# Adding weighted expert results to a DRAM accumulator by indirect transfers

### Which function is being tuned?

```python
x = layer_norm(ALPHA * h + mix, ln1_g[l], ln1_b[l])          # x1, 2048 x 1024 f32
# hierarchical_moe: top-1 of 4 groups, top-2 of 8 experts in it
wts = pg_sel[:, None] * topv / jnp.sum(topv, -1, keepdims=True)
eid = (gsel[:, None] * EXPERTS_PER_GROUP + topi).reshape(-1)
order = jnp.argsort(eid); tok = order // TOP_K
hgu = lax.ragged_dot(xt[tok], w_gate_up, sizes)
g, u = jnp.split(hgu, 2, axis=-1)
ys = lax.ragged_dot(jax.nn.silu(g) * u, w_down, sizes)
ys = ys * wts.reshape(-1)[order][:, None]
out = jnp.zeros((t, dm)).at[tok].add(ys)
x = layer_norm(ALPHA * x + out, ln2_g[l], ln2_b[l])          # the output
```

### Which lines change?

The merge stage stores each tile of x1 a second time, to `acc`. The slot table holds a token number and a weight (divided by ALPHA) for each slot; an unused slot points to one of 128 spare rows behind the tokens, with weight 0. In the expert stage VectorE multiplies the result by the slot's weight while it copies it out, and GpSimd adds the 128 rows to `acc` by an indirect accumulating transfer; the plain `ys` stores and the zero stores are gone. The last stage loads `acc`, normalises (with EPS divided by ALPHA squared) and stores, in a new loop with one tile buffer of four slots and all transfers on SyncE.

```diff
 # merge stage
                     act.dma_start(x1[bass.ts(t - 2, P), :], y[:, u, :]).then_inc(stored[u], 16)
+                    act.dma_start(acc[bass.ts(t - 2, P), :], y[:, u, :]).then_inc(stored[u], 16)
 # route stage
-            sp.wait_ge(consts, 7)
-            sp.dma_start(slot_token.rearrange("(t p) n -> t (p n)", p=P), zero[:]).then_inc(zeroed, 16)
+            sp.wait_ge(consts, 8)
+            sp.dma_start(x1_pad, zero[:]).then_inc(zeroed, 16)
+
+            sp.wait_ge(spared, 2)
+            sp.dma_start(slot_pair.rearrange("(t p) n -> t (p n)", p=P), spare[:].rearrange("t p n -> t (p n)")).then_inc(zeroed, 16)
...
-                    pool.indirect_dma_start(out=slot_token, out_offset=bass.IndirectOffsetOnAxis(ap=slots[:, c, t:t + 1], axis=0),
-                                            in_=tok[:, t:t + 1], in_offset=None).then_inc(scattered, 16)
+                    pool.indirect_dma_start(out=slot_pair, out_offset=bass.IndirectOffsetOnAxis(ap=slots[:, c, t:t + 1], axis=0),
+                                            in_=pair[:, t, c, :], in_offset=None).then_inc(scattered, 16)
 # expert stage
-            with sp.Fori(n, MAXT + 1) as g:
-                sp.dma_start(ys[bass.ts(g, P), :], zero[:]).then_inc(rest, 16)
...
+            def add_rows(g):
+
+                pool.wait_ge(y_out, g + 2)
+                settled(pool, passed)
+                nc.gpsimd.tensor_copy(idx_out[:], idx[:, bass.ds(g, 1)]).then_inc(picked_out, 1)
+                pool.wait_ge(picked_out, g + 1)
+                settled(pool, passed)
+                pool.indirect_dma_start(out=acc, out_offset=bass.IndirectOffsetOnAxis(ap=idx_out[:, 0:1], axis=0),
+                                        in_=yo[:], in_offset=None, compute_op=ALU.add).then_inc(added, 16)
...
                 pool.wait_ge(x_turned, 2 * b0 + 2)
                 gather(b0 + 1)
+                if not first:
+                    add_rows(b0 - 1)
...
-                dve.wait_ge(stored, 16 * (g + 1))
-                nc.vector.tensor_scalar(yo[:], py[:], 1.0, None, ALU.mult).then_inc(y_out, 1)
+                dve.wait_ge(added, 16 * (g + 1))
+                nc.vector.tensor_scalar(yo[:], py[:], weight[:, bass.ds(g, 1)], None, ALU.mult).then_inc(y_out, 1)
 # last stage, new loops (NB = 4, NT = 16)
+            def load(t):
+                sp.dma_start(z[:, t % NB, :], acc[t * P:(t + 1) * P, :]).then_inc(loaded[t % NB], 16)
+
+            def store(t):
+                sp.wait_ge(finished, t + 1)
+                sp.dma_start(out[0, t * P:(t + 1) * P, :], z[:, t % NB, :]).then_inc(stored[t % NB], 16)
+
+            for t in range(NB):
+                load(t)
             for src, dst in ((ln_g, gam), (ln_b, bet)):
                 sp.dma_start(dst[:], src.to_broadcast([P, D])).then_inc(vec_in, 16)
+            for t in range(NT):
+                store(t)
+                if t >= 1 and t + NB - 1 < NT:
+
+                    sp.wait_ge(stored[(t - 1) % NB], 16 * ((t - 1) // NB + 1))
+                    load(t + NB - 1)
...
+            for t in range(NT + 2):
+                if t < NT:
+                    count(t)
+                if 1 <= t <= NT:
+                    invert(t - 1)
+                if t < NT:
+                    average(t)
+                if t >= 2:
+                    times_gamma(t - 2)
```

More of the change, by code:

```diff
@@ L1184, in _, with merge_phase @@
                     copied_blocks = [j for j, c in scores_at[n] if c == groups[j] - 1]
-def merge_phase(nc, ident, w_hi, w_lo, oa, ob, gates, x, subln_g, ln_g, ln_b, x1):
+def merge_phase(nc, ident, w_hi, w_lo, oa, ob, gates, x, subln_g, ln_g, ln_b, x1, acc):
     KA, KB = A_Q // P, B_V // P
@@ L1324, in _ @@
             for u in range(2):
-                act.sem_inc(stored[u], 16)
+                act.sem_inc(stored[u], 32)
             def root(t):
@@ L1353, in _ @@
             for u in range(2):
-                act.wait_ge(stored[u], 16 * (NT // 2 + 1))
+                act.wait_ge(stored[u], 32 * (NT // 2 + 1))
         @block.gpsimd
@@ L1401, in norm @@
                 dve.wait_ge(xin_in[u], 16 * (k + 1))
-                dve.wait_ge(stored[u], 16 * (k + 1))
+                dve.wait_ge(stored[u], 32 * (k + 1))
                 nc.vector.scalar_tensor_tensor(y[:, u, :], xin[:, u, :], ALPHA, psw[:], ALU.mult, ALU.add).then_inc(y_done, 1)
@@ L1436, in _, with route_phase @@
             over_steps(dve, step)
-def route_phase(nc, ident, x1, w_group, b_group, w_router, b_router, slots, wts, bounds, slot_token, raw, load_raw):
+def route_phase(nc, ident, x1, w_group, b_group, w_router, b_router, bounds, slot_pair, x1_pad, raw, load_raw):
     NL = NG + NE
@@ L1460, in route_phase @@
         desc_i, desc = ph.sb("desc_i", [P, EPG], I32), ph.sb("desc", [P, EPG])
-        tok_i, tok = ph.sb("tok_i", [P, NT], I32), ph.sb("tok", [P, NT])
-        zero = ph.sb("zero", [MAXT + 1, P])
+        tok_i, pair = ph.sb("tok_i", [P, NT], I32), ph.sb("pair", [P, NT, 2, 2])
+        spare_i, spare = ph.sb("spare_i", [MAXT + 1, P], I32), ph.sb("spare", [MAXT + 1, P, 2])
+        zero = ph.sb("zero", [P, D])
+        slots = ph.sb("slots", [P, 2, NT], I32)
         gm, km, z, pg, m1, m2, e2, rr = (ph.sb(n, [P, NT, 1]) for n in ("gm", "km", "z", "pg", "m1", "m2", "e2", "rr"))
@@ L1481, in route_phase @@
         chain, exp_in, exp_out, counted, zeroed, scattered = (ph.sem(n) for n in ("chain", "exp_in", "exp_out", "counted", "zeroed", "scattered"))
-        placed, raw_in = ph.sem("placed"), ph.sem("raw_in")
+        placed, raw_in, spared = ph.sem("placed"), ph.sem("raw_in"), ph.sem("spared")
         block = ph.block()
@@ L1515, in _ @@
             nc.gpsimd.memset(zero[:], 0.0).then_inc(consts, 1)
+            nc.gpsimd.iota(spare_i[:], [[1, P]], base=SEQ, channel_multiplier=0).then_inc(consts, 1)
             nc.gpsimd.memset(fold[:], 0.0).then_inc(fold_step, 1)
@@ L1521, in _ @@
                                         pattern=[[-1, NL]], channel_multiplier=1).then_inc(fold_step, 1)
-            pool.wait_ge(zeroed, 16)
+            pool.wait_ge(zeroed, 32)
             pool.wait_ge(placed, 1)
@@ L1612, in _ @@
             dve.sem_inc(logits, 1)
+            dve.wait_ge(consts, 8)
+            nc.vector.memset(spare[:, :, 1], 0.0).then_inc(spared, 1)
+            nc.vector.tensor_copy(spare[:, :, 0], spare_i[:]).then_inc(spared, 1)
             dve.wait_ge(split, 1)
@@ L1642, in _ @@
             tt, ts, red = nc.vector.tensor_tensor, nc.vector.tensor_scalar, nc.vector.tensor_reduce
-            dve.wait_ge(consts, 7)
             link(nc.vector.tensor_copy(desc[:], desc_i[:]))
-            link(nc.vector.tensor_copy(tok[:], tok_i[:]))
+            link(nc.vector.tensor_copy(pair[:, :, 0, 0], tok_i[:]))
+            link(nc.vector.tensor_copy(pair[:, :, 1, 0], tok_i[:]))
             def first_of_best(vals, best, key, sel, n):
@@ L1677, in _ @@
             link(nc.vector.reciprocal(pg[:], z[:]))
-            link(ts(rr[:], e2[:], 1.0, None, ALU.add))
+            link(ts(rr[:], e2[:], 1.0, ALPHA, ALU.add, ALU.mult))
             link(nc.vector.reciprocal(rr[:], rr[:]))
-            link(tt(wts[:, 0, :].unsqueeze(2), pg[:], rr[:], ALU.mult))
-            link(tt(wts[:, 1, :].unsqueeze(2), wts[:, 0, :].unsqueeze(2), e2[:], ALU.mult))
+            link(tt(pair[:, :, 0, 1:2], pg[:], rr[:], ALU.mult))
+            link(tt(pair[:, :, 1, 1:2], pair[:, :, 0, 1:2], e2[:], ALU.mult))
             dve.wait_ge(product, NBATCH + 1)
@@ L1698, in _, with expert_phase @@
             nc.vector.tensor_copy(slots[:], slot_f[:]).then_inc(placed, 1)
-def expert_phase(nc, ident, x1, slot_token, bounds, raw, load_raw, ys):
+def expert_phase(nc, ident, x1, slot_pair, bounds, raw, load_raw, acc):
     EARLY = 4
@@ L1726, in expert_phase @@
         yo = ph.sb("yo", [P, D])
-        zero = ph.sb("zero", [P, D])
-        tab = ph.sb("tab", [MAXT + 1, P])
+        tab = ph.sb("tab", [MAXT + 1, P, 2])
         idx = ph.sb("idx", [P, MAXT + 1], I32)
-        idx1 = ph.sb("idx1", [P, 1], I32)
+        weight = ph.sb("weight", [P, MAXT + 1])
+        idx_in = ph.sb("idx_in", [P, 1], I32)
+        idx_out = ph.sb("idx_out", [P, 1], I32)
         p_gate, p_up = ph.ps("p_gate", [P, FF]), [ph.ps(f"p_up{p}", [P, BANK]) for p in range(PIECES)]
@@ L1740, in expert_phase, with tiles @@
             ph.sem(n) for n in ("gate_done", "up_done", "silu_done", "h_done", "h_turned", "h_hi", "h_lo"))
-        down_done, y_out, stored = ph.sem("down_done"), ph.sem("y_out"), ph.sem("stored")
-        zeroed, rest = ph.sem("zeroed"), ph.sem("rest")
+        down_done, y_out, added, picked_out = ph.sem("down_done"), ph.sem("y_out"), ph.sem("added"), ph.sem("picked_out")
+        zeroed = ph.sem("zeroed")
         block = ph.block()
-        def tiles(eng, e):
-            b0 = eng.value_load(bounds[0:1, bass.ds(e, 1)], min_val=0, max_val=MAXT - 1)
+        def tiles(eng, e, least=0):
+            b0 = eng.value_load(bounds[0:1, bass.ds(e, 1)], min_val=least, max_val=MAXT - 1)
```

(159 more changed lines are left out.)

23 lines of the change are left out of this document (2 added, 21 removed).

### What does the profiler show before the change?

One profiled execution on the slowest core, in us unless ns is written; L12 is line 12 of the kernel. 1 busy time (PEld: TensorE's weight loads), 2 busy tenths in 40 slices (PEclk: granted clock), 3 DMA queues, 4 the chain that ended last, 5 costly groups with the idle time before them and its releaser, 6 DMA issues. The chain is left out here.

```text
span 3278.1 us, 48413 instructions
## 1 busy us (share of the span) xinstructions
PE 2736.7 (83%) x14667; PEld 2331.9 (71%) x14668; DVE 1652.1 (50%) x3041; ACT 1140.1 (35%) x1832; POOL 793.0 (24%) x629
## 2 busy tenths in 40 slices
PE   2999996999868987789889998528999999999910
PEld 1888885888656766679778886317888888888810
DVE  5233333111168987745444453426565556666568
ACT  2111112111145655444311110215465455556522
POOL 2111110000011111123213233053343233324346
PEclk9999998999979998967699999759999999999965
DMA  4444434322245224055333331528687577768566
GB/s 148 144 144 144 144 132 170 128 89 90 85 104 112 59 62 111 13 147 139 96 128 114 109 114 43 185 99 331 247 307 284 215 284 282 288 235 314 212 217 219
DMA packets 254031, 531.85 MB, mean 162 GB/s; under 512 B 38800, under 2 KB 133264, under 8 KB 247696
## 3 DMA queue, kind: packets, MB, share of 16 engines
q1 hardware_dynamic: 166752, 386.92, 34.8%
q10 hardware_dynamic: 70032, 88.61, 7.5%
q0 software_dynamic: 17184, 55.60, 5.3%
HBM read 400.98 MB, written 130.07 MB: 162 GB/s over the span
## 5 line engine op out<-in xcount | busy, mean ns | idle before, releaser
L1769 DVE TENSOR_TENSOR e_wl<-rw_raw,e_wh 128x1024 fp32r<-128x1024 f32 (+1 forms) x288 | 370.0, 1329 | 45.6 <-ACT e_wh L1915 45.6
L1915 ACT ACTIVATE e_wh<-rw_raw 128x1024 fp32r<-128x1024 f32 (+1 forms) x384 | 377.8, 1053 | 15.8 <-DMA rw_raw<-w_gate_up 11.8
L1769 POOL TENSOR_TENSOR e_wl<-rw_raw,e_wh 128x1024 f32 (+1 forms) x96 | 234.5, 2470 | 298.3 <-ACT e_wh L1915 298.2
L301 PE MATMUL j_pg<-qkv_w_hi,j_xh 128*128 128x512 f32 (+1 forms) x640 | 242.4, 379 | 1.5 <-DVE j_xl L419 1.5
L303 PE MATMUL j_pg<-qkv_w_lo,j_xh 128*128 128x512 f32 (+1 forms) x640 | 237.3, 371 | 0.0
L302 PE MATMUL j_pg<-qkv_w_hi,j_xl 128*128 128x512 f32 (+1 forms) x640 | 236.4, 369 | 0.0
L1864 PE MATMUL e_p_up<-e_wh,e_xh 128*128 128x256 f32 (+1 forms) x784 | 225.4, 287 | 0.0
L1866 PE MATMUL e_p_up<-e_wl,e_xh 128*128 128x256 f32 (+1 forms) x784 | 221.7, 283 | 0.0
L1865 PE MATMUL e_p_up<-e_wh,e_xl 128*128 128x256 f32 (+1 forms) x784 | 221.6, 283 | 0.0
L1118 DVE TENSOR_SCALAR_CACHE_REDUCE b_sc<-b_s 128x512 f32<-128x512 f32 (+3 forms) x320 | 179.2, 605 | 31.3 <-issue 22.8
L1037 PE MATMUL b_o<-b_vhl,b_th 128*128 128x256 f32 x544 | 156.6, 349 | 37.3 <-DVE b_tl L1157 21.5
(11 more groups left out here) (319 smaller groups left out, 7238.1 us busy)
## 6 DMA issues: line engine op xcount, KB each, us to landing
rw_raw<-w_gate_up SPq DMA_DIRECT2D x256, 512.0 KB, 6.8
rw_raw<-w_down SPq DMA_DIRECT2D x128, 512.0 KB, 7.9
ys<-e_yo ACTq DMA_DIRECT2D x49, 512.0 KB, 7.5
gates<-g_out ACTq DMA_DIRECT2D x16, 1024.0 KB, 4.8
m_gt<-gates SPq DMA_DIRECT2D x16, 1024.0 KB
qk_hi<-j_qkh ACTq DMA_DIRECT2D x16, 832.0 KB, 4.5
qk_lo<-j_qkl ACTq DMA_DIRECT2D x16, 832.0 KB, 6.9
p_raw<-w_in SPq DMA_DIRECT2D x8, 1152.0 KB, 7.8
```

Of the source, the lines that this page charges most:

```text
L301: nc.tensor.matmul(out, xh[:, u, ks], w_hi[:, k, cs], start=(k == 0), stop=False)
L1769: (nc.gpsimd if done is w_lo_pool else nc.vector).tensor_tensor(wl[:, slot(e, s), :], raw[:, s:s + 1, :], f(wh[:, slot(e, s), :]), ALU.sub ...
L1915: nc.scalar.activation(wh[:, slot(e, s), :], raw[:, s:s + 1, :], ACT.Copy).then_inc(w_hi, 1)
```

### How fast was the old version?

| what | us |
|---|---|
| median of 3 runs | 3284.62 (3274.95 to 3290.21) |
| profiled execution, its time / its span | 3279.65 / 3278.1 |
| TensorE busy | 2736.7 (83%) |
| VectorE busy | 1652.1 (50%) |
| GpSimd busy | 793.0 (24%) |
| `ys` store from issue to landing, median of 49 | 7.5 |
| `ys` row gather `o_y` from issue to landing, median of 32 | 5.1 |
| x1 store `x<-m_y` to landing, min / median / max of 16 | 2.6 / 7.0 / 8.1 |
| busy share of TensorE from 3050 to 3100 us | 49.85 of 50.00, granted clock 1.00 |

### Did it help?

Run time stayed within half a per cent, up by 0.45%.

Measured: 3297.01 us, median of 11 runs (3290.7 to 3302.42), beside 3283.53 us (3274.95 to 3290.21) of the kernel before: 1.0045 times as long, 95% interval 1.0033 to 1.0056, or 11 to 18 us more. 3307 us, between 3286 and 3326, was predicted. The runs of the first two experiments were set against further runs of the kernel before, with a median of 3278.62 us, so their ratios to it are compared and not their times.

The account below looks back on a forecast made before the run. Expert stage bound by TensorE and unchanged; the tail behind it, in a closed circle of 9.9 us a pass, ends at 3298.5 us. Merge and route add about 5, zero stores give back about 2; predicted 3307 us, 3286 to 3326.

Parts of the forecast that it names:

- The new loop ties a load to work just done: Last stage: tile u's load waits for the store, beta and gamma of u-3; 9.9 us a pass against 7.67.
- The sum of the tail, 20 us more: Everything behind the last result copy at 3130.4 us: ends at 3298.5 us, 20 us more than 3278.1.
- last add and barrier: Behind the last result copy: index copy, issue and landing to about 3140.5 us, then the barrier to 3142.5.
- first loads: Start of the last stage: four loads ahead of gamma and beta, about 12 us, to 3154.5 us.
- four passes free of a load's wait: Last stage, the tiles loaded ahead: four passes of 3.4 us, to 3168 us.
- twelve bound passes: Last stage, the passes that wait for a load: twelve of 9.9 us, to 3287 us.
- the end: Last gamma, beta, store and end of the kernel: 11.5 us, to 3298.5 us.
- The bound pass: Last stage: VectorE 3.2, beta 2.34, issues with semaphores about 1.0, landing about 3.4; 9.9 us in all.
- The expert stage stays as it is: Expert stage: bound by TensorE; new transfers have a tile of some 19 us to land, so no change.
- The first tile: Start of the expert stage: the zero stores taken away give back about 2 us.
- Merge and route, about 5 us more: The merge's second store and the padding stores ahead of the route's loads add about 5 us.
- The way to the other side: Loads land in 2.6 us, first four overlap better, first expert starts sooner: about 3286 us, no change.

Follow-up runs that it names:

- first two experiments: Changed kernel with eight last-stage buffers instead of four: 3230.57 us; changed kernel with GpSimd's splits waiting for VectorE's slice 0 split: 3281.83 us, 1.001 times the kernel before.

### Why was the prediction right?

The direction was right, and 3297.01 us lies in the range of 3286 to 3326 us; the size, 13.5 us between the medians, was forecast as 22. Of the chances given, the outcome, 0.45% slower, falls under "within 0.5%" (0.24) and not under the favoured "slower by over 0.5%" (0.66). The main cause is the one that was named: in the new last stage each load waits for work just done, and a tile takes 9.53 us for 7.67 before. Two things in the expert stage were missed, 10.7 us less and 11.6 us more. That they nearly cancel is luck: without the second the kernel would have come to some 3285 us (3297.0 less 11.6, an estimate), at the lower edge of the range.

1. **The new loop ties a load to work just done: right, and the main cause.** The load of a tile is issued behind the store of three tiles before, and that waits for beta and gamma of a tile that VectorE ends in the pass just before. Forecast: 9.9 us a pass against 7.67 before. Measured: twelve passes bound by a load in 114.4 us (3162.1 to 3276.5), 9.53 each, with VectorE waiting 81.4 us for the loads. With eight buffers in place of four and nothing else changed, the pass fell to 3.65 us, the stage from 148.2 to 82.6 us, and the kernel to 3230.57 us, 1.4% below the kernel before (3278.62 us beside it). So the work that the change takes out of the last stage (VectorE's 117.73 us become 48.96) is a real saving that four buffers, in this order of loads and stores, gave away whole; whether four would do in another order was not run. One reading of this step was wrong, without harm to the sum, since 7.67 us was read from the trace: GpSimd's two gathers did not pace the old loop. There VectorE was busy almost without a gap (9.59 of 10 us in a stretch), GpSimd waited 0.81 us a pass for VectorE's gamma after its gathers were done, and VectorE's first addition took 3.29 us beside GpSimd's beta for 1.28 of the second. So the old pass ran from beta through the additions, statistics and gamma to the next beta.

2. **The sum of the tail, 20 us more: mis-sized by 6.** The profile of after has 14.1 us more behind the last copy: 9.4 up to the first load and 4.7 from there. The terms, forecast and measured: last add and barrier 12.1 and 13.5; first loads 12 and 10.45; four passes free of a load's wait 13.5 and 10.2; twelve bound passes 119 and 114.4; the end 11.5 and 13.2. The bound pass was put together almost rightly: landing 3.8 to 4.5 us for the 3.4 assumed, VectorE 2.8 for 3.2, and issues and semaphores about half of the 1.0 assumed. That profile has the shortest such stage: five other profiles with four buffers took 151.0 to 153.6 us from the first load to the end, for 148.2 here, so the sum may be off by less than 6. The last add is dear because nothing is left to hide it: 14.8 us from the last copy to the next stage's first load, 6.6 with the adds left out.

3. **"The expert stage stays as it is": right only in sum, by luck.** Its first tile came 10.7 us earlier and the 48 others took 11.6 us more.
   - *The first tile: about 2 us back was forecast, 10.7 measured.* Before, 15 stores of zeros stood on SyncE ahead of the second expert's weights. Put back where they had stood, they took 17.34 us to issue, TensorE's wait in the first tile rose from 0.4 to 11.8 us (10.2 in the kernel before), and the first tile from 38.4 to 52.3 us (49.1 before). Put back 15 us earlier in the stage they cost 4.2 us, and those by way of the first gather. It is the moment that made them dear.
   - *The later tiles: nothing was forecast, 11.6 us more measured, and not from the adds.* With the adds left out altogether the stretch still took 911.0 us (911.1 with them). The change also took the result's store off ScalarE's queue, and ScalarE had lost 72.7 us in 30 places between that store and its next table load. Without that it reaches the next expert's weights some 2 us sooner, and GpSimd begins its first split (the subtraction that leaves the low part of a weight slice; ScalarE writes the high part first) before VectorE begins its own. Here is one expert's start before (start, duration, engine; x2 and x3 are instructions in a row; e_h is VectorE's work ahead of its split, e_wh the high part and e_wl the low):

```profile
2521.06 2.94 ACT L1915 ACTIVATE e_wh<-rw_raw 128x1024 f32 x3
2521.69 0.42 DVE L1979 TENSOR_TENSOR e_h<-e_act_g,e_p_up 128x256 f32<-128x256 f32 x1 [1.42 <-PE e_p_up L1866]
2522.36 1.23 DVE L1769 TENSOR_TENSOR e_wl<-rw_raw,e_wh 128x1024 f32 x1 [0.24 <-ACT e_wh L1915]
2523.38 4.83 POOL L1769 TENSOR_TENSOR e_wl<-rw_raw,e_wh 128x1024 f32 x2 [9.07 <-ACT e_wh L1915]
```

   and after:

```profile
2508.22 2.94 ACT L1935 ACTIVATE e_wh<-rw_raw 128x1024 f32 x3
2510.54 5.72 POOL L1778 TENSOR_TENSOR e_wl<-rw_raw,e_wh 128x1024 f32 x2 [2.14 <-ACT e_wh L1935]
2510.60 0.42 DVE L1991 TENSOR_TENSOR e_h<-e_act_g,e_p_up 128x256 f32<-128x256 f32 x1 [1.41 <-PE e_p_up L1888]
2510.94 3.08 DVE L1778 TENSOR_TENSOR e_wl<-rw_raw,e_wh 128x1024 f32 x1
...
2512.90 3.36 POOL L1778 TENSOR_TENSOR e_wl<-rw_raw,e_wh 128x1024 f32 x1
```

   ScalarE starts on the slices 0.63 us ahead of e_h before and 2.38 us ahead of it after. Before, VectorE goes first and takes 1.23 us. After, GpSimd goes first, and VectorE ends 1.12 us behind GpSimd's first split (2514.02 against 2512.90), as if it had stood still until then; GpSimd's second split is then the long one, 3.36 us. VectorE's next work is what TensorE waits for, once for each expert. Two runs take the clash away. With GpSimd made to wait for VectorE's split, that split takes 1.21 us again and the stretch 896.9 us, adds included, and the kernel 1.001 times the time before. With the adds left out, where the split still took 3.08 us, a store put back on ScalarE brought it to 1.22 us and the stretch to 903.8. The Trainium skill, on the page "SBUF — State Buffer", section "Who interferes with whom", says that a VectorE instruction with two inputs in SBUF contends with a GpSimd instruction that reads SBUF, and that "Issue order, not op shape, decides who blocks." The trace agrees: the same split cost VectorE 1.23 us in one order and 3.08 us in the other.

4. **Merge and route, about 5 us more: 2.9 measured** from the merge stage's first tile to the first gather, 486.4 us for 483.5. Six other profiles with the same two stages as the changed kernel lay between 483.6 and 488.4 us, so that a cost is there is not shown.

5. **The way to the other side** was that loads land in 2.6 us, that the first four loads overlap better and that the first expert's start gains what the zero stores held up, with no change as its end. The loads landed in 3.8 to 4.5 us and the first loads took 10.45 us for the 12 assumed. The last came in full, 10.7 us; the clash on the split took it back. Why ScalarE loses 2 to 3 us where it issues the store and starts the next expert's tile stays open; only that the loss comes and goes with the store is shown.

### What carries over to other kernels?

In a loop that loads into the buffer it stores from, count how far the work that lets the next load start lies behind the work that waits for it: here four buffers left a closed circle of beta, store, load and statistics (9.53 us a pass, for 3.65 with eight), and work taken out of the loop beside that circle does not shorten it. When a transfer moves from one engine's queue to another, ask also what the first engine will now do sooner, and with whom that collides. Stores that nobody waits for can still hold up the loads behind them on their queue, as the 15 stores of zeros did here, and what they cost depends on the moment (13.9 us of the first tile in one place, 4.2 in another).

### What did the runs show of the hardware?

- An indirect add of 128 rows of 4 KB to DRAM landed in a median of 9.6 us (5.8 to 10.2), beside the weight loads, where the plain store had taken 7.5; GpSimd's instruction took 1.73 us, and 1.12 us for a gather. With a tile of 19 us to land in, that cost this stage nothing (911.1 us with, 911.0 without).
- Two splits on VectorE and GpSimd stood in each other's way whole, not in part: 3.08 us for 1.23, ending 1.12 us behind GpSimd's split, and 3.36 us for 2.36 of GpSimd's next. The same shows beside GpSimd's beta: VectorE's addition took 3.29 us for 1.28 in the kernel before, and with eight buffers a shift of one column took 1.15 us for 0.16, ending when beta ended.
- Fifteen stores of 512 KB in a row took 17.34 to 17.66 us to issue on SyncE, some 1.2 us each, for 0.33 us of a single store on the same queue in the last stage.
